# A gated output bias moved from matmuls into the residual's input, with affines split between two engines and new orders

**Trace summary.** One profiled execution on the slowest core, in us unless ns is written; L12 is line 12 of the kernel. 1 busy time (PEld: TensorE's weight loads), 2 busy tenths in 40 slices (PEclk: granted clock), 3 DMA queues, 4 the chain that ended last, 5 costly groups with the idle time before them and its releaser, 6 DMA issues.

```text
span 599.8 us, 12485 instructions; the slowest of 8 cores (591.2 to 599.8 us)
## 1 busy us (share of the span) xinstructions
PE 518.9 (87%) x4121; PEld 264.8 (44%) x4121; DVE 365.1 (61%) x562; ACT 287.9 (48%) x385; POOL 332.5 (55%) x360
## 2 busy tenths in 40 slices
PE   0049999979899989999999999899999999998770
PEld 0044456425444464345544554346444644653230
DVE  3985627538798246853677257825783486362867
ACT  3333367144636545728563744646473747334130
POOL 6230360106757752886268643876388548466683
PEclk9978899979999999999999999899999999999695
DMA  8999999961543791249134952378226622641213
GB/s 169 198 168 184 216 234 164 189 216 56 95 105 101 193 231 25 83 143 282 36 72 143 283 71 37 103 227 201 35 90 205 132 36 85 207 153 21 103 70 140
DMA packets 68177, 82.50 MB, mean 138 GB/s; under 512 B 29937, under 2 KB 52081, under 8 KB 67986
## 3 DMA queue, kind: packets, MB, share of 16 engines
q1 hardware_dynamic: 57794, 64.46, 41.0%
q0 software_dynamic: 10320, 17.24, 17.4%
HBM read 64.57 MB, written 16.78 MB: 136 GB/s over the span
## 4 chain that ended last, share of the span: by engine, by line
POOL 23%; PE 23%; DMA 13%; issue 12%; ACT 10%; DVE 9%; SPq 8%; DVEq 0%; POOLq 0%; ACTq 0%
PE pF L437 14%; POOL fball L1227 7%; DMA win<-w_in 6%; POOL fball L1229 5%; SPq L351 4%; DMA arena<-arena 4%; SPq L345 4%; ACT hT L635 3%; ACT arena L677 3%; PE pF L505 3%; PE pF L459 2%; DVE arena L926 2%; PE pF L482 2%; POOL scr L1199 2%; DMA hT<-xn 2%
## 5 line engine op out<-in xcount | busy, mean ns | idle before, releaser
L437 PE MATMUL pF<-hT,win 128*128 128x512 bf16 x1280 | 283.5, 382 | 10.9 <-DMA win<-w_in 6.1
L437 PEld LDWEIGHTS pF<-hT,win 128*128 128x128 bf16 x1280 | 125.1, 98 | 164.4 <-issue 18.6
L505 PE MATMUL pF<-wout,arena 128*128 128x512 bf16 x448 | 107.8, 384 | 3.0 <-DVE wout L991 1.7
L613 ACT ACTIVATE xn<-xin,lstat 128x1024 bf16<-128x1024 f32 x29 | 36.0, 1241 | 79.3 <-POOL lstat L1178 77.8
L1227 POOL TENSOR_TENSOR fball<-fball,gpbt 128x1024 f32<-128x1024 f32 x28 | 65.8, 2351 | 14.9 <-ACT fball L684 14.9
L1229 POOL TENSOR_TENSOR fball<-fball,gpbt 128x1024 f32<-128x1024 f32 x28 | 66.0, 2357 | 4.0
L505 PEld LDWEIGHTS pF<-wout,arena 128*128 128x128 bf16 x448 | 43.3, 99 | 54.7 <-issue 6.3
L1199 POOL TENSOR_TENSOR scr<-ubuf 128x527 f32<-128x527 f32 x32 | 34.9, 1090 | 57.2 <-DVE arena L887 31.6
L887 DVE SCALAR_TENSOR_TENSOR arena<-scr,ubuf 128x512 bf16<-128x512 f32 x32 | 22.1, 690 | 70.8 <-POOL scr L1203 32.6
L684 ACT ACTIVATE fball<-fball,fstat 128x1024 f32<-128x1024 f32 x28 | 34.6, 1234 | 40.9 <-POOL fstat L1188 40.9
L844 DVE SCALAR_TENSOR_TENSOR vsrc<-pF,colt,arena 128x512 bf16<-128x512 f32 x32 | 35.4, 1138 | 23.9 <-ACT arena L642 12.8
(11 more groups left out here) (141 smaller groups left out, 679.5 us busy)
## 6 DMA issues: line engine op xcount, KB each, us to landing
fball<-x SPq DMA_DIRECT2D x30, 512.0 KB, 7.5
xin<-x SPq DMA_DIRECT2D x29, 512.0 KB, 8.5
y<-fball SPq DMA_DIRECT2D x28, 512.0 KB, 3.1
win<-w_in POOLq DMA_DIRECT2D x5, 1024.0 KB, 50.7
v<-vsrc SPq DMA_DIRECT2D x64, 68.0 KB, 2.6
arena<-arena SPq DMA_DIRECT2D x64, 64.0 KB, 2.4
wout<-w_ada POOLq DMA_DIRECT2D x4, 512.0 KB, 17.5
arena<-w_ada POOLq DMA_DIRECT2D x4, 512.0 KB, 27.7
```

Source lines behind the costliest of these rows:

```text
L437: ins = e.matmul(bk[:], lhsT=win[:, kc, m * 128:(m + 1) * 128], rhs=hT[:, kc, :], start=(kc == 0), stop=(kc == 7))
L505: e.matmul(bk[:], lhsT=lhs, rhs=wout[:, kc, h * 512:(h + 1) * 512], start=(kc == 0), stop=False)
L613: e.activation(out=dst, in_=xt[0:np_, :], func=AF.Identity, bias=nm[0:np_, :], scale=rs[0:np_, :]).then_inc(S["xn"], 1)
```

**Timings so far.**

| quantity | value |
|---|---|
| time, median of 3 runs (lowest to highest) | 602.98 us (601.33 to 602.99) |
| the profiled execution: its time / span of its slowest core | 601.34 us / 599.8 us |
| busy in the span: PE, DVE, ACT, POOL | 518.9, 365.1, 287.9, 332.5 us |
| busy in the middle stage 275 to 340 us: PE, DVE, ACT, POOL | 63.05, 37.69, 36.89, 41.58 us |
| busy in the tail 535 to 600 us: PE, DVE, ACT, POOL | 40.57, 39.73, 18.71, 41.21 us |

**Task.**

```python
shift, scale, gate = jnp.split(jax.nn.silu(c) @ w_ada + b_ada, 3, axis=-1)
h = layer_norm(x) * (1.0 + scale) + shift
u_a, z_a, glu_b, z_b = split(h @ w_in + b_in)          # 512, 512, 1024, 512 wide
pooled = causal_multiscale_pool(u_a)                   # windows 2, 4, 8, 16, minus u_a itself
y_a = (group_linear(pooled) + b_pool) * ls_pool * silu(z_a)
v = glu_b[..., :512] * sigmoid(glu_b[..., 512:])
v = silu(layer_norm(causal_depthwise_conv31(v)) * ln_conv_g + ln_conv_b)
y_b = (v @ w_pw + b_pw) * silu(z_b)
y = concat(y_a, y_b) @ w_out + b_out
out = layer_norm(2 ** 0.25 * x + gate * y) * ln_post_g + ln_post_b
```

**Patch.** The bias matmul of each output projection goes. Once, VectorE makes gate * b_out / alpha for all 128 partitions; GpSimd adds it to each block of the residual's x, between and behind the pooling sums. Of each tile's four affines, blocks 2 and 3 move from ScalarE and GpSimd to VectorE, as the last tile's did before; those of the tile before the last stay on GpSimd. The orders of several queues change: in tile 1 the u projections come before the group matmuls and the pointwise matmuls after za; ScalarE's pass for block 1 comes before the convolution's last activation.

```diff
 def out_proj(b, i):
     for kc in range(8):
-        e.matmul(bk[:], lhsT=lhs, rhs=wout[...], start=(kc == 0), stop=False)
-    e.matmul(bk[:], lhsT=onesbf[:], rhs=bprow[...], start=False, stop=True).then_inc(S["op"], 1)
+        ins = e.matmul(bk[:], lhsT=lhs, rhs=wout[...], start=(kc == 0), stop=(kc == 7))
+    ins.then_inc(S["op"], 1)

+def on_dve(n):
+    return n % 4 >= 2 and n // 4 != NT - 2

 def residual(b, i):                                   # VectorE
-    e.wait_ge(S[sem], cnt)
+    e.wait_ge(S["xb"], n + 1)

+def add_bias(n):                                      # GpSimd
+    e.wait_ge(S[sem], cnt)
+    e.tensor_tensor(out=ft, in0=ft, in1=bpre[:], op=ALU.add).then_inc(S["xb"], 1)

 # VectorE, stage k
                     stats_x(nx)
                     stats_x(nx + 1)
+                if b >= 1:
+                    times_g(4 * (b - 1) + 2)
+                    plus_b(4 * (b - 1) + 2)
                 glu(k, 0)
                 glu(k, 1)
                 glu(k, 2)
                 glu(k, 3)
+                if b >= 1:
+                    times_g(4 * (b - 1) + 3)
+                    plus_b(4 * (b - 1) + 3)
 ...
                 for mo in range(4):
                     yb_out(b, mo)
 ...
 # VectorE, the last tile
-                    last_times_g(2)
+                    times_g(4 * k + 2)
+                    residual(k, 6)
                     rs_last(2)
-                    last_plus_b(2)
-                    residual(k, 6)
+                    plus_b(4 * k + 2)
                     residual(k, 7)

 # ScalarE, stage k
                 sig_out(k, 0)
                 sig_out(k, 1)
-                if b >= 1:
-                    final(4 * (b - 1) + 2)
                 sig_out(k, 2)
                 sig_out(k, 3)
-                if b >= 1:
-                    final(4 * (b - 1) + 3)
 ...
                         final(4 * b)
+                        final(4 * b + 1)
                         for j in range(4):
                             lnv_out(k, j)

 # GpSimd, stage k
-                if b >= 1:
-                    rs_f(4 * (b - 1) + 3)
                     rs_x(nx)
-                if b >= 1:
-                    affine(4 * (b - 1) + 2)
                     rs_x(nx + 1)
-                if b >= 1:
-                    affine(4 * (b - 1) + 3)
                 window_sums(k, 0)
                     rs_x(nx + 2)
+                window_sums(k, 1)
                     rs_x(nx + 3)
-                window_sums(k, 1)
-                if not more:
-                    rs_f(4 * b)
-                    affine(4 * b)
+                if b >= 0:
+                    add_bias(4 * b)
                 window_sums(k, 2)
+                    add_bias(4 * b + 1)
                 window_sums(k, 3)
+                    add_bias(4 * b + 2)
+                    add_bias(4 * b + 3)
 ...
             b = NT - 1
+            rs_f(4 * (b - 1))
+            affine(4 * (b - 1))
+            add_bias(4 * b)
+            add_bias(4 * b + 1)
+            add_bias(4 * b + 2)
             rs_f(4 * (b - 1) + 1)
             affine(4 * (b - 1) + 1)
+            add_bias(4 * b + 3)
```

More of the change, by code:

```diff
@@ L53 @@
     "csq", "std", "lnv", "f_std", "fin",
-    "init", "bzero", "repi", "wconv", "bmask", "modcol", "rep", "gate", "bprow", "fold", "htm", "htv", "l_mv", "l_nm",
+    "init", "repi", "wconv", "bmask", "modcol", "rep", "gate", "bpre", "fold", "htm", "htv", "l_mv", "l_nm",
     "pooled", "cvo", "var", "rstd", "cnorm", "vh", "v", "yb", "ya", "opev", "f_mv", "f_nm", "timesg", "affd",
     "dchain",
-    "identf", "halou", "halov", "wsum", "f_rs", "aff", "pchain",
+    "identf", "halou", "halov", "wsum", "xb", "f_rs", "aff", "pchain",
 )
@@ L76, in pf_groups @@
             order += [("gate", 0, 0), ("gate", 0, 1)]
+        if k > 1:
+            order += [("pw", b, j) for j in range(4)] + [("gl", b, j) for j in range(4)]
+        order += [("u", k, j) for j in range(4)]
         if k == 1:
[L78 to L82, removed]
+            order += [("gl", 0, j) for j in range(4)] + [("za", 1, j) for j in range(4)]
+            order += [("pw", 0, j) for j in range(4)]
         if k < NT - 1:
-            order += [(kind, k, j) for kind in ("za", "zb", "cv") for j in range(4)]
+            order += [(kind, k, j) for kind in ("za", "zb", "cv") for j in range(4) if (kind, k) != ("za", 1)]
             if k > 0:
@@ L152, in build_nc @@
         colt = sb("colt", [128, NCOL], F32)
-        bprow = sb("bprow", [128, D], BF16)
+        bpre = sb("bpre", [128, D], BF16)
         gpbt = sb("gpbt", [128, 2 * D], F32)
@@ L256, in build_nc @@
         gate = gpbt[:, 0:D]
-        boutst = gpbt[0:1, D:2 * D]
+        boutst = gpbt[:, D:2 * D]
         def xslot(n):
@@ L286, in fslot, with rank @@
                     "d_l3", 16, "d_stl3", n - NF)
+        def on_dve(n):
+            return n % 4 >= 2 and n // 4 != NT - 2
+        def rank(n):
+            return sum(on_dve(i) == on_dve(n) for i in range(n + 1))
         def sp(e):
@@ L320, in store @@
                 if i < 2:
-                    e.wait_ge(S["aff"], n + 1)
+                    if on_dve(n):
+                        e.wait_ge(S["affd"], 2 * rank(n))
+                    else:
+                        e.wait_ge(S["aff"], rank(n))
                     e.dma_start(out=y[n * 128:(n + 1) * 128, :], in_=ft).then_inc(S[st], 16)
@@ L324, in store @@
                     for h in range(2):
-                        e.wait_ge(S["affd"], 2 * (i - 2) + h + 1)
+                        e.wait_ge(S["affd"], 2 * rank(n) + h - 1)
                         e.dma_start(out=y[n * 128:(n + 1) * 128, h * 512:(h + 1) * 512],
@@ L382, in sp @@
                     e.wait_ge(S["xn"], 9)
-                    e.dma_start(out=boutst, in_=rows[1:2, :]).then_inc(S["d_bout"], 16)
+                    e.dma_start(out=boutst, in_=rows[1:2, :].broadcast_to([128, D])).then_inc(S["d_bout"], 16)
                 to_channels(k)
@@ L499, in out_proj @@
                         e.wait_ge(S["fold"], 8)
-                        e.wait_ge(S["bprow"], 2)
                 bk = take("op", b, i)
@@ L504, in out_proj @@
                            else ybk(b)[:, kc - 4, s * 128:(s + 1) * 128])
-                    e.matmul(bk[:], lhsT=lhs, rhs=wout[:, kc, h * 512:(h + 1) * 512], start=(kc == 0), stop=False)
-                e.matmul(bk[:], lhsT=onesbf[:], rhs=bprow[:, h * 512:(h + 1) * 512],
-                         start=False, stop=True).then_inc(S["op"], 1)
+                    ins = e.matmul(bk[:], lhsT=lhs, rhs=wout[:, kc, h * 512:(h + 1) * 512],
+                                   start=(kc == 0), stop=(kc == 7))
+                ins.then_inc(S["op"], 1)
             e.wait_ge(S["init"], 1)
@@ L551, in pe @@
                         ins.then_inc(S["gmod"], 1)
-                    for j in range(4):
-                        in_proj("u", k, j, j)
-                if k > 0:
+                if k > 1:
                     pointwise(b)
@@ L557, in pe @@
                         group_linear(b, g)
-                if k != 1:
-                    for j in range(4):
-                        in_proj("u", k, j, j)
+                for j in range(4):
+                    in_proj("u", k, j, j)
+                if k == 1:
+                    for g in range(4):
+                        group_linear(b, g)
                 if k < NT - 1:
@@ L563, in pe @@
                         in_proj("za", k, j, 4 + j)
+                    if k == 1:
+                        pointwise(b)
                     if k == 0:
@@ L682, in final @@
                 ft, _, _, _, rs, nm, _, _, _, _ = fslot(n)
-                e.wait_ge(S["f_nm"], n + 1)
+                e.wait_ge(S["f_nm"], rank(n))
                 e.activation(out=ft, in_=ft, func=AF.Identity, bias=nm, scale=rs).then_inc(S["fin"], 1)
@@ L734, in act @@
                     norm_x(nx + 1)
-                if k == 1:
-                    for j in range(4):
-                        lnv_out(b, j)
                 if k == 0:
@@ L745, in act @@
                 u_out(k, 0)
[L746 to L750, removed]
+                if k == 0:
+                    norm_x(nx + 1)
+                for j in range(1, 4):
+                    u_out(k, j)
                 if k == 0:
@@ L753, in act @@
                     norm_x(nx + 3)
-                if k == 1:
-                    norm_x(nx + 2)
                 if more:
-                    za_out(k, 0)
-                    za_out(k, 1)
+                    if k > 1:
+                        norm_x(nx + 2)
+                    for j in range(4):
+                        za_out(k, j)
+                    if k == 1:
+                        for j in range(4):
+                            lnv_out(b, j)
+                        norm_x(nx + 2)
                     if k > 0:
                         norm_x(nx + 3)
-                    za_out(k, 2)
-                    za_out(k, 3)
                     for j in range(4):
@@ L790, in act @@
                         lnv_out(k, j)
```

(97 more changed lines are left out.)

3 lines of the change are left out of this document (1 added, 2 removed).

**Estimate beforehand.** TensorE was taken to bound the kernel where the change acts; 10.5 us (bias matmuls) + 3.5 (u evictions) + 3 (shorter ScalarE queue) - 9 (VectorE) = 8 us gained, so 595 us, range 587 to 603 us.

**Effect.** The edit cost 5.9% of the run time.

| quantity | before | changed |
|---|---|---|
| time, median (lowest to highest) | 602.19 us (601.33 to 602.99) | 640.45 us (632.27 to 664.27) |
| ratio, with its 95% interval | | 1.059 (1.0488 to 1.0693) |
| the profiled execution: time / span of its slowest core | 601.34 / 599.8 us | 639.44 / 637.9 us |

The change made the kernel slower by about 6%, 38 us by the medians. The ratio leaves out executions in which one die ran slower than the other at a lower granted clock, as in the one of 664.27 us. The page of the changed kernel: span, then busy time of each engine.

The account below looks back on a forecast made before the run.

Parts of the forecast that it names:

- the price of that place: VectorE's affine between gated-unit products and pointwise evictions: 1 to 2 us of new waiting in each of six stages, about 9 us.
- The sum: Whole kernel: 10.5 + 3.5 + 3 - 9 = 8 us gained, so 595 us.
- the wait on the u evictions: Middle stages: TensorE's 3.5 us of waits on the u evictions, behind ScalarE's normalization, should mostly vanish.
- The slower case that was named: VectorE's affines meet GpSimd's passes: halves take 2.66 us, not 0.75; 23 us over six stages, 618 us; chance of slower 0.14.
- Eight bias matmuls of 0.21 us fewer: Output projections on TensorE: 0.21 us less each, eight per tile, about 50 ahead of the tail, worth about 10.5 us.
- VectorE's price: The loss on VectorE in six middle stages: about 9 us of new waiting for the bank that the pointwise eviction frees.
- The two ends: Tail: four more GpSimd additions but an earlier start, counted as zero; the start of the kernel got no term.

**Why the prediction was wrong.**

**The main cause.** Two affines per stage (gain and bias of the last normalization, of 128 tokens each) were put into VectorE's queue at the place where TensorE waits for VectorE: one ahead of the gated-unit products, which free the PSUM banks of the group matmuls, and one between these and the pointwise evictions, which free those of u, the next part of the input projection. With nothing changed but their place, behind the evictions, the kernel took 599.15 us, 0.9927 of the kernel before (0.9885 to 0.9969), where the changed kernel stood at 1.059, 640.45 us. With only the second moved it was 1.0333: the first is worth about 24 us and the second, on top of it, about 16.

**The step that failed** is the price of that place, put at 1 to 2 us of new waiting in six stages, 9 us in all. From the convolution of tile 1 to that of tile 7 the changed kernel took 395.8 us on core 6, and 352.8 us with both affines behind the evictions: the place cost 43 us. The stretch from the pointwise matmuls to the convolution grew by 8.3 us in a middle stage. The sum had priced one affine only, the second, and at its undisturbed 2.8 us. Three things were left out:

- The first affine had no price at all. VectorE had been idle for 2.0 us ahead of the products in the kernel before, and the affine took 5.7 us; the group matmuls waited 3.5 us in the stage (1.54 + 3 x 0.66).
- The second affine cost a wait of 3.0 us on the evictions, not 1 to 2. The wait was the same 3.0 us where GpSimd was kept away and both affines took 2.7 us.
- TensorE's clock. Up to 331.7 us the granted clock of this stage was 1.00; in the wait for the evictions it fell to 0.50, and it rose again at 338.5 us, 4.2 us after the u matmuls had begun, so 6.8 us ran at 1.2 and not at 2.4 GHz. The 96 matmuls of the input projection that follow (u, za and zb) took 22.8 us (334.28 to 357.06), and 20.9 us before (313.02 to 334.66 less a wait of 0.77): 1.9 us more.

Together 3.5 + 3.0 + 1.9 us, less 0.8 us for the wait on the u evictions that vanished, are 7.6 of the 8.3 us. With the affines behind the evictions the granted clock of the middle was 1.00 again. That the clock dips because TensorE waits is what the order of events suggests; no run held the one without the other. The Trainium skill ("TensorE: Matmul & The Clock Gate", Part 1) says that the low clock is the default and that activity releases it; the fall to 0.50 in the wait agrees.

**The slower case that was named**, VectorE's affines meeting GpSimd's passes, gave 618 us, and was set aside because GpSimd should then be waiting for u. It was not: it was in its own affine of block 1, and the first affine took 5.7 us instead of 2.7. So the meeting took place. By TensorE's waits it is the smaller part: with GpSimd's affine held back until both of VectorE's were done, these waits came to 21.7 us on core 4, where they were 33.6 us in the changed kernel, and u still waited 3.0 us in a stage. The times do not tell the two apart. Behind the evictions the affines no longer met GpSimd's passes either; with GpSimd's affine held back until the first of VectorE's was done, the kernel still took 632.18 to 635.92 us, since the meeting moved to the second one; and where it was held back until both were done, its hold delayed the stores and loads (647.59 us). So the time of a kernel without any meeting stays open.

**What held.** Eight bias matmuls of 0.21 us fewer made the stretch with the output projection 1.7 us shorter, and the wait on the u evictions went. With the affines behind the evictions, the middle from the convolution of tile 1 to that of tile 7 took 352.8 us on core 6 and not 363.3 us, 10.5 us less, and 14.6 us less on average over the eight cores; the sum had 17 us without VectorE's price.

**The two ends** were put at nothing, and there the design loses what the middle gains. The forecast did not look at the start. In tile 1 the pointwise matmuls now come after za and wait 3.9 us on every core for ScalarE, against 2.1 us on average before, and this tile's convolution starts 4.1 us later on average in the changed kernel and 4.8 us later with the affines behind the evictions; that the new order of tile 1 causes it is likely, but no run undid it. The tail was put at zero. In the changed kernel that came out (83.9 us behind the last convolution, 84.0 before), but as soon as the middle runs well it takes 5.1 us more, with a wait of 11 us in the last stage, because GpSimd's additions and its 1/std are then late. So of the 14.6 us 4.7 us were left in the mean span of the eight cores (590.3 against 595.0 us). With the bias on GpSimd and all affines of the stages back on ScalarE and GpSimd, 1.0049 of the time before (1.001 to 1.0088), it was the same: the middle 6.3 us shorter, tile 1 4.5 us later, the tail 3.5 us longer.

**What to carry to other kernels.**

Work that nobody waits for belongs behind the work of the same queue that frees another engine's buffers; an engine with a third of its time idle is still full at the one place where the busiest engine waits for it. Before moving a pass there, follow that queue through one stage with start times, and ask what each later instruction frees and when it is needed; a share of busy time does not show it. A wait inserted to keep two engines apart can sit ahead of stores and loads in a third queue and cost more than the meeting.

**What the runs showed of the hardware.**

VectorE passes with two inputs from SBUF and GpSimd passes did not run side by side when they met: the first affine pass took 2.37 us and not 1.27, having started while GpSimd's pass ran and ended 1.1 us after it (323.21 and 322.12 us); GpSimd's next pass took 3.15 us and not 2.35, and a one-column step on GpSimd, 0.22 us alone, took 2.26 us beside VectorE's normalization. The pooling's last step, 0.69 us on average before, took 1.24 us on average over the changed kernel, because the additions on GpSimd stand right behind the sums (one such step took 2.39 us beside an addition): 17.5 us more of VectorE's time that the forecast did not have. Products and evictions, which read one input from PSUM, showed no such stretch (products 1.14 us before, 1.12 after; four of them took 4.27 us with a GpSimd pass of 2.36 us inside). The Trainium skill ("SBUF — State Buffer", Who interferes with whom) says that a VectorE instruction with two SBUF inputs contends with a GpSimd instruction that reads SBUF, and that the ports they share are an exclusive lock; these numbers agree.
